# Earlier ctx, later masks and a new order of the first expert units in a hybrid block

### What is the reference?

```python
u  = modulate(rmsnorm(x, pre_mix_g), sh_a, sc_a)
uc = modulate(rmsnorm(ctx, pre_mix_g), csh_a, csc_a)
rq, rk, rv, rg, dq, dk, dv, gr, gd = split_cols(u @ w_in)   # the same of uc for keys and values
p_ret  = ...   # 4 heads: bidirectional retention, scores times decay masks gamma^|i-j|
p_diff = ...   # 8 heads: differential softmax attention
mix = (sigmoid(gr) * p_ret + sigmoid(gd) * p_diff) @ w_out
x = x + ga_a * rmsnorm(mix, post_mix_g)
f = modulate(rmsnorm(x, pre_ffn_g), sh_f, sc_f)
# PEER: 8 heads, 128 x 128 product keys, the best 16 of 16384 experts for each token and head
sc  = einsum(f @ w_q, sub_keys); s_fin, idx = top_k(...); g = softmax(s_fin)
act = gelu(einsum('td,ted->te', f, u_tab[idx]))
out = x + ga_f * rmsnorm(einsum('te,ted->td', g * act, v_tab[idx]), post_ffn_g)
```

### Which lines change?

In the start, ctx is loaded after the first two weight pieces; its sums, turns, modulation and split move behind those of x, the turns into head 0. Loops over retention heads are written out. The distance masks are made after tile 3 of a head (VectorE) and tile 4 (ScalarE). The mix is no longer copied from PSUM: ScalarE squares each half there with a running total, VectorE multiplies it by the gain into `f_sb`, and two fused operations replace parts of the residual. Turn, queries and scores of a tile become three functions set between parts of `mix`. Work of units 0 to 3 is placed anew.

```diff
-FIRST_TILE = (0, 1, 2, 4)
+FIRST_TILE = (0, 1, 2, 4, 5)
+TOPKS = [(((1, 0), (1, 1)), ((1, 2), (1, 3)), (), ()), (((2, 0), (2, 1)), ((2, 2), (2, 3)), (), ()),
+         (((3, 0), (3, 1)), ((3, 2), (3, 3)), (), ()),
+         (((4, 0), (4, 1)), ((4, 2), (4, 3)), ((5, 0), (5, 1)), ((5, 2), (5, 3)))]
+TOPKS += [tuple(((n + 2, g),) for g in range(4)) for n in range(4, UNITS - 2)] + [((),) * 6] * 2
...
 # loads
-        load(x_in[:, NT:NTA, :], ctx_v, "ld_ctx")
...
         ret_load(0, 1)
+        load(x_in[:, NT:NTA, :], ctx_v, "ld_ctx")
...
 # TensorE
-        for t in range(NT, NTA):
-            turn_x(t)
-        with pe.Fori(0, RH // 2) as i:
+        for i in range(RH // 2):
...
                 for u in range(NTA + NT):
-                    if u in FIRST_TILE:
+                    if h == 0 and u in (2, 3):
+                        turn_x(NT + u - 2)
+                    if h == 0 and u in FIRST_TILE:
                         pe.wait_ge(s("ut_split"), FIRST_TILE.index(u) + 1)
...
-        for i in range(3):
-            mix(i)
+        mix(0)
+        mix(1)
         keys_of(0, 6)
-        queries_of_tile(0)
-        for i in range(3, 6):
-            mix(i)
-        queries_of_tile(1)
-        mix(6)
+        mix(2, 0, 6)
+        turn_f(0)
+        mix(2, 6)
+        tile_queries(0)
+        mix(3, 0, 1)
+        tile_scores(0)
+        mix(3, 1)
+        mix(4)
+        mix(5)
+        turn_f(1)
+        mix(6, 0, 2)
+        tile_queries(1)
+        mix(6, 2, 3)
+        tile_scores(1)
...
 # TensorE, weighted_sum(n), behind row e
-                if n == 0:
-                    if e == 3:
-                        mix(7)
-                    elif e == 7:
-                        queries_of_tile(2)
-                    elif e == 11:
-                        queries_of_tile(3)
-                elif n == 1:
-                    if e in (5, 9):
-                        query_product(1, e // 9)
-                    elif e == 13:
+                if (n, e) == (0, 3):
+                    mix(6, 3)
+                elif (n, e) == (1, 3):
+                    mix(7)
+                elif (n, e) in ((0, 11), (1, 11)):
+                    turn_f(2 + n)
+                    tile_queries(2 + n)
+                    tile_scores(2 + n)
+                elif n == 2:
+                    if e in (7, 15):
+                        query_product(1, e // 15)
+                    if e == 15:
                         key_scores(1)
...
 # ScalarE
+        scale_u(0)
+        act.wait_ge(s("ret_w_1"), 16)
+        do(slots[1][2], slots[1][0]).then_inc(s("ret_first_hi"), 1)
+        scale_u(1)
+        act.wait_ge(s("ld_ctx"), 16)
+        act.drain()
+        x_sums(NT, NTA)
+        scale_u(2)
...
+                    if h == 0 and u in (1, 2):
+                        copy_x(NT + u - 1)
+                        scale_u(2 + u)
+                    if u == 4:
+                        masks()
...
-        def mix_copy(i):
+        def mix_square(i):
             t, n = MIX[i]
+            second = MIX[i][0] in [m[0] for m in MIX[:i]]
+            total = half_ss[:, 4 * second + t:4 * second + t + 1]
             act.wait_ge(s("mix"), i + 1)
-            do(f_sb[:, t, n * 512:(n + 1) * 512], ps[:, 4 + i % 2, :]).then_inc(s("mix_out"), 1)
-        def mix_sum(t):
+            if i >= 2:
+                act.drain()
+            do(square_b[:, i % 2 * 512:(i % 2 + 1) * 512], ps[:, 4 + i % 2, :], ACT.Square, accum_out=total)\
+                .then_inc(s("mix_summed"), 1)
             act.drain()
-            do(square_b, f_sb[:, t, :], ACT.Square, accum_out=ss[:, t:t + 1])
-            act.drain()
-            do(rms[:, t:t + 1], ss[:, t:t + 1], ACT.Sqrt, scale=1.0 / D, bias=eps_t).then_inc(s("mix_rms"), 1)
+            if second:
+                do(rms[:, t:t + 1], total, ACT.Sqrt, scale=1.0 / D, bias=half_ms[:, t:t + 1]).then_inc(s("mix_rms"), 1)
+            else:
+                do(half_ms[:, t:t + 1], total, ACT.Identity, scale=1.0 / D, bias=eps_t)
+        do(csig[:, 0:1], eps_t, ACT.Sqrt)
...
 # VectorE
+        split_u(0)
+        split_u(1)
+        dve.wait_ge(s("x_rms"), 2)
+        scale_x(NT, NTA)
+        split_u(2)
...
+                    if h == 0 and u in (1, 2):
+                        copy_x(NT + u - 1)
+                        split_u(2 + u)
+                    if u == 3:
+                        distances()
...
-        def residual_x1(t):
+        def mix_scale(i):
+            t, n = MIX[i]
+            dve.wait_ge(s("mix_summed"), i + 1)
+            half = slice(n * 512, (n + 1) * 512)
+            tt(f_sb[:, t, half], ps[:, 4 + i % 2, :], row_ga[:, half], ALU.mult).then_inc(s("mix_scaled"), 1)
+        def residual(t):
             dve.wait_ge(s("mix_rms"), t + 1)
             dve.reciprocal(rstd[:, t:t + 1], rms[:, t:t + 1])
             dve.drain()
-            stt(f_sb[:, t, :], f_sb[:, t, :], rstd[:, t:t + 1], row_ga, ALU.mult, ALU.mult)
-            dve.drain()
-            tt(x1[:, t, :], x1[:, t, :], f_sb[:, t, :], ALU.add).then_inc(s("x1_ready"), 1)
-        def residual_f(t):
+            stt(x1[:, t, :], f_sb[:, t, :], rstd[:, t:t + 1], x1[:, t, :], ALU.mult, ALU.add).then_inc(s("x1_ready"), 1)
+            dve.drain()
+            tt(f_sb[:, t, :], x1[:, t, :], row_af, ALU.mult)
             dve.wait_ge(s("x1_rms"), t + 1)
             dve.reciprocal(rstd[:, 4 + t:5 + t], rms[:, 4 + t:5 + t])
             dve.drain()
-            stt(f_sb[:, t, :], x1[:, t, :], rstd[:, 4 + t:5 + t], row_af, ALU.mult, ALU.mult)
-            dve.drain()
-            tt(f_sb[:, t, :], f_sb[:, t, :], row_bf, ALU.add).then_inc(s("f_ready"), 1)
+            stt(f_sb[:, t, :], f_sb[:, t, :], rstd[:, 4 + t:5 + t], row_bf, ALU.mult, ALU.add).then_inc(s("f_ready"), 1)
...
-        def first_unit():
-            dot_products(0, 0)
-            weights(0, 0)
-            topk(1)
-            dot_products(0, 1)
-            weights(0, 1)
-            residual_x1(2)
-            dot_products(0, 2)
-            residual_f(2)
-            weights(0, 2)
-            residual_x1(3)
-            dot_products(0, 3)
-            residual_f(3)
-            weights(0, 3)
         def unit(n):
             for g in range(len(GROUPS if n < UNITS - 1 else LAST_GROUPS)):
                 dot_products(n, g)
-                if n == 1:
-                    topk(2 + g // 2, 2 * (g % 2))
-                    topk(2 + g // 2, 2 * (g % 2) + 1)
-                elif n + 2 < UNITS:
-                    topk(n + 2, g)
+                if n >= 4:
+                    for m, part in TOPKS[n][g]:
+                        topk(m, part)
                 weights(n, g)
-                if g == 1:
+                if (n, g) == (0, 0):
+                    mix_scale(5)
+                if n < 4:
+                    for m, part in TOPKS[n][g]:
+                        topk(m, part)
+                if n < 2 and g in (1, 2):
+                    (mix_scale, residual)[g - 1](6 + n if g == 1 else 2 + n)
+                if g == 1 and n >= 1:
                     accumulate(n - 1)
...
-        residual_x1(0)
-        residual_f(0)
+        mix_scale(0)
+        mix_scale(1)
+        residual(0)
+        mix_scale(2)
         topk(0)
-        residual_x1(1)
-        residual_f(1)
-        first_unit()
-        for n in range(1, UNITS):
+        mix_scale(3)
+        residual(1)
+        mix_scale(4)
+        for n in range(UNITS):
             unit(n)
```

More of the change, by code:

```diff
@@ L251, in build @@
     assert at[0] <= 672, at[0]
+    half_ss, half_ms = ssq[:, 0:8], ssq[:, 8:12]
     rowsT = work[:, 0:P]
@@ L441, in turn_x @@
             if t >= 2:
-                pe.wait_ge(s("xt_act"), t - 1)
-                pe.wait_ge(s("xt_dve"), t - 1)
+                pe.wait_ge(s("xt_act"), t if t > NT else t - 1)
+                pe.wait_ge(s("xt_dve"), t if t > NT else t - 1)
+            first = 2 * (t % 2) if t < NT else 0
             for k in range(KT):
-                last = pe.transpose(ps[:, 2 * (t % 2) + k // 4, (k % 4) * P:(k % 4 + 1) * P],
+                last = pe.transpose(ps[:, first + k // 4, (k % 4) * P:(k % 4 + 1) * P],
                                     x_in[:, t, k * P:(k + 1) * P], ident)
@@ L484, in turn @@
                     pe.wait_ge(s("r_tfree"), 6 * h + t + 1)
-                    if t == 1 and b == 0:
-                        pe.wait_ge(s("xt_act"), NTA)
-                        pe.wait_ge(s("xt_dve"), NTA)
                     if t == 1:
@@ L695, in keys_of, with turn_f @@
             last.then_inc(s("keys_turned"), 1)
-        def queries_of_tile(t):
+        def turn_f(t):
             pe.wait_ge(s("f_ready"), t + 1)
-            if t == 2:
-                pe.wait_ge(s("mix_out"), 2 * NT)
             first = 0 if t < 2 else 4
+            if t >= 2:
+                pe.wait_ge(s("mix_scaled"), 5 + t)
             for k in range(KT):
@@ L706, in queries_of_tile, with tile_queries @@
             last.then_inc(s("f_turned"), 1)
+        def tile_queries(t):
```

(134 more changed lines are left out.)

### What does the profiler show before the change?

How to read it: one execution, slowest core, us unless ns; L and a number is a source line. 1 busy time by engine, 2 the same in 40 slices (tenths; PEclk the granted TensorE clock), 3 DMA queues, 4 the chain that set the end, 5 groups by cost and what they waited for, 6 DMA issues and landing times.

```text
span 2331.7 us, 24105 instructions
## 1 busy us (share of the span) xinstructions
PE 1985.6 (85%) x8169; PEld 1230.7 (53%) x8169; DVE 1368.0 (59%) x3068; ACT 599.0 (26%) x1422; POOL 815.8 (35%) x586
## 2 busy tenths in 40 slices
PE   4899989889977999899887887787787888887787
PEld 3688877778767999454333333343333333333332
DVE  4322224544447353377777777767767777777765
ACT  5111123333333231242221221222122221222223
POOL 0322232211112333134444444444444444444441
PEclk8999999999999999999999899999999999999998
DMA  7111112121211133289999999999999999999996
GB/s 297 55 38 53 45 71 101 64 81 63 81 73 55 37 109 114 108 354 374 422 421 421 421 415 422 421 399 421 422 398 421 413 420 422 409 404 421 422 421 277
DMA packets 87741, 628.75 MB, mean 270 GB/s; under 512 B 9856, under 2 KB 11744, under 8 KB 13536
## 3 DMA queue, kind: packets, MB, share of 16 engines
q0 software_dynamic: 73728, 536.90, 55.7%
q1 hardware_dynamic: 13920, 90.71, 10.4%
HBM read 625.48 MB, written 2.10 MB: 269 GB/s over the span
## 4 chain that ended last, share of the span: by engine, by line
PE 52%; DMA 30%; DVE 11%; ACT 3%; issue 2%; DVEq 2%; POOL 0%; SPq 0%; ACTq 0%
PE ps L771 13%; DMA region_ab<-in_peer_uv,wring 11%; PE ps L415 10%; DMA work<-in_peer_uv,wring 9%; PE ps L422 8%; PE ps L423 8%; PE ps L424 8%; DMA wring<-in_peer_uv,wring 5%; DMA region_u<-in_peer_uv,wring 2%; PE ps L572 2%; DMA region_ab<-in_ctx 1%; DVE region_ab L1500 1%; DVE work L1500 1%; PE ps L520 1%; PE ps L599 1%
## 5 line engine op out<-in xcount | busy, mean ns | idle before, releaser
L1577 POOL DMA_INDIRECT work<-in_peer_uv,wring x188 | 219.5, 1168 | 344.4 <-PE ps L771 265.9
L1577 POOL DMA_INDIRECT region_ab<-in_peer_uv,wring x186 | 212.9, 1145 | 262.3 <-PE ps L771 245.7
L1500 DVE CUSTOM_DVE_ANT_0 work<-work,region_z 128x1024 f32<-128x1024 f32 x188 | 228.3, 1225 | 125.0 <-DMA work<-in_peer_uv,wring 118.1
L1500 DVE CUSTOM_DVE_ANT_0 region_ab<-region_ab,region_z 128x1024 f32<-128x1024 f32 x186 | 225.5, 1225 | 114.5 <-DMA region_ab<-in_peer_uv,wring 107.5
L771 PE MATMUL ps<-work,wring 128*128 128x512 f32 x380 | 185.7, 638 | 38.7 <-ACT wring L800 38.7
L771 PE MATMUL ps<-region_ab,tables 128*128 128x512 f32 x380 | 183.0, 628 | 38.2 <-ACT tables L800 38.2
L771 PE MATMUL ps<-work,tables 128*128 128x512 f32 x372 | 178.4, 626 | 42.9 <-ACT tables L800 42.9
L800 ACT ACTIVATE wring<-wring 128x4 f32<-128x4 f32 (+2 forms) x162 | 33.6, 207 | 691.2 <-DVE wring L1500 690.6
L771 PE MATMUL ps<-region_ab,wring 128*128 128x512 f32 x364 | 177.2, 635 | 37.2 <-ACT wring L800 37.2
L422 PE MATMUL ps<-w_slots,u_hi 128*128 128x256 f32 (+1 forms) x416 | 144.7, 348 | 18.2 <-POOL w_slots L1616 6.6
L771 PEld LDWEIGHTS ps<-work,wring 128*128 128x128 f32 x380 | 76.2, 204 | 144.4 <-issue 118.5
(11 more groups left out here) (252 smaller groups left out, 3952.5 us busy)
## 6 DMA issues: line engine op xcount, KB each, us to landing
region_z<-in_w_mod SPq DMA_DIRECT2D x16, 1024.0 KB, 4.8
wring<-in_w_ret SPq DMA_DIRECT2D x8, 1024.0 KB, 6.7
region_z<-in_w_gate SPq DMA_DIRECT2D x8, 1024.0 KB, 4.8
region_ab<-in_w_branch SPq DMA_DIRECT2D x8, 1024.0 KB, 4.9
wring<-in_w_q SPq DMA_DIRECT2D x8, 1024.0 KB, 6.0
wring<-in_w_diff SPq DMA_DIRECT2D x4, 1536.0 KB, 8.5
tables<-in_w_diff SPq DMA_DIRECT2D x4, 1536.0 KB, 7.9
wring<-in_w_mod SPq DMA_DIRECT2D x2, 2048.0 KB, 14.9
```

The costliest lines, as they stand in the source:

```text
L1500: dve.tensor_tensor_reduce(rows, rows, f_sb[:, t, :], 1.0, 0.0, ALU.mult, ALU.add, dots[:, b, e:e + 1]).then_inc(s("dots_done"), 1)
L1577: pool.indirect_dma_start(out=slot[i % NSLOTS], out_offset=None, in_=peer_uv[:, :], in_offset=bass.IndirectOffsetOnAxis(ap=idxs[:, n % NT, ...
```

### How fast was the old version?

| what | value |
|---|---|
| median of 3 runs | 2337.62 us (2335.19 to 2338.83) |
| profiled execution, its own time | 2333.48 us |
| its span | 2331.7 us |
| busy: PE, DVE, POOL, ACT | 85%, 59%, 35%, 26% |
| gather queue (q0) | 73728 packets, 536.90 MB, 55.7% of 16 engines |
| GB/s in most slices from the 18th of 40 on | 421 |
| chain that ended last | PE 52%, DMA 30%, DVE 11%, ACT 3% |

### What was predicted before the run?

Bound by the expert-row gather from about 980 us (some 1275 us at 421 GB/s), by TensorE before. Start 11 to 12 us, gather start 6 and pause 6 make 24 us together: 2313 us, range 2302 to 2327.

### Faster or slower?

The edit saved 1.0% of the run time.

The changed kernel takes 2314.73 us (median of 4 runs, 2309.36 to 2316.80) against 2338.22 us (4 runs, 2335.19 to 2339.17): a ratio of 0.9898, 95% interval 0.9877 to 0.9919, so 23.5 us less.

What follows compares the result with a forecast made beforehand.

Steps and rivals of the forecast that it cites:

- The masks: Start, head 0: distance masks made after the fourth tile, so TensorE's 9.77 us wait behind VectorE goes.
- The first product 4 us sooner: Start: weights split and modulation made ahead of the ctx sums, TensorE's first matmul moves from 50.30 to about 46.
- The two ctx turns: Start: now standing between projections, they cost about 2 us back, leaving 11 to 12 us for the start.
- The mix to the first gather: Before the first gather: chain 4.5 us shorter, query products 5.51 to under 4; gather from 979.44 to near 973, 6 us.
- The pause: Early gather, 1020 to 1040: queries spread over units 0 and 1, behind sums, cost 0 to 3 us, not 7; 6 gained.
- The way to slower: Units 0 to 3: VectorE finds next rows late, slots dry by 9 us each, 36 lost, about 2349 us; slower 0.05.

### Why the total came out right, and which steps did not

The main cause of the 23.5 us is work taken off the path ahead of the first gather of expert rows; behind it the gather runs at about 421 GB/s and its stage grew in no run, so what was won ahead of it was kept. The time from the start to the first scores of retention head 0 fell from 111.5 to 99.4 us, and from the turns of the mixed heads, just ahead of w_out, to the first gather from 49.2 to 43.0 us; the gather's own stage fell from 1352.3 to 1347.6 us. The parts add up on the clock as well: masks made late alone, in the kernel before, took 2326.24 us against 2335.88 (ratio 0.9958), and the new residuals and order of units without the new start 2322.80 us (ratio 0.9943); 9.6 and 13.1 make 22.7 of 23.5 us. The 95% intervals of the two are wide, 6.5 to 13.1 us and 9.3 to 17.3 us. The new residuals were not run alone: that the 13.1 us are theirs follows only from the new order of units having made no difference (below).

- **The masks: right, with a part of the price not counted.** The step said that TensorE's wait of 9.77 us for VectorE's distance masks goes when they are made after the fourth tile, where VectorE has time to spare. Alone it is worth 9.6 us. In that kernel a wait of 2.28 us was left, and what made up for it was not in the sum: behind the long wait TensorE went on at a mean granted clock of 0.74 (between its levels of 1.2 and 2.4 GHz), behind the short one at 1.00, and from the first turn to the first scores it took 34.9 us in place of 37.7. Not seen either: the four mask operations took 8.82 us while GpSimd was splitting weights beside them, and 2.94 us in the new place.
- **The first product 4 us sooner: not in the profiled execution, seen in two others.** It was said to come at about 46 us, with ctx, the second input, loaded and summed later. It came at 50.19, as before at 50.30; two kernels with the same start, which differ from the changed one only in the placing of later work, showed 46.03 and 47.01. In the profiled execution TensorE had stood 3.17 us for weights, and the last modulation products, which all else there waits for, then ran at a granted clock of 0.50 (1.2 GHz); in the execution that reached 46.03 it had stood 2.00 us and they ran at 1.00. The two executions:

```profile
34.78 3.64 PE L438 MATMUL ps<-region_u,csil 128*32 128x512 f32 x16 [3.17 <-DMA region_u<-in_w_mod]
38.35 3.58 PE L466 MATMUL ps<-small_t,work 128*128 128x2 f32 x16
```

```profile
33.95 1.92 PE L438 MATMUL ps<-region_u,csil 128*32 128x512 f32 x16 [2.00 <-DMA region_u<-in_w_mod]
35.80 1.95 PE L466 MATMUL ps<-small_t,work 128*128 128x2 f32 x16
```

  The step left TensorE's clock out. That the start still came out at 12.1 us, against the 11 to 12 forecast, is luck: the 4 us were missing, and the uncounted faster run from the first turn on stood in for them. The two other kernels reached the first scores 16.7 and 15.8 us sooner than before. The two ctx turns, put at 2 us, cost about 1.4 (an estimate: from the first turn to the first scores the changed kernel took 36.2 us, and the kernel with the masks late alone 34.9). What the new place of ctx is worth in the median stays open: it was not run alone, and the masks, residuals and units leave 0.8 us for it, less than these runs resolve.
- **The mix to the first gather: right.** A copy, a table load and a full-width pass were to go from the chain to f, 4.5 us, and the queries to run at full clock, 6 us in all. The stage fell by 6.2 to 6.5 us in the four kernels that have the new residuals, and the query products from 5.51 to 3.73 us. One reading was loose: the 4.5 us were to come out of TensorE's wait before the turn of f, which was only 3.83 us long. That wait fell to 1.05 us, and four matmuls of the mix, 1.7 us, moved from ahead of the turn to behind it; together these are the 4.5.
- **The pause: its size nearly right, by luck as far as the runs show, and its reason wrong.** The step said that the early pause of the gather, with the queries spread over units 0 and 1 (a unit is 16 gathered rows for each token of one tile and head) and behind the sums, would cost 0 to 3 us in place of 7, 6 us gained. At the place it named, 1020 to 1040 us, the rate did rise from 246 to 386 GB/s, and the gather's stage shortened by 4.7 us. But the pause was moved, not removed: over 240 us, from 8 us behind its start on, the gather lost 15.4 us before and 13.7 after, now also at 1140 to 1200 us. VectorE stood 10.08 us in unit 3 for the scores of head 1, which the new order puts behind the last row of unit 2, and the gather fell to 349 to 376 GB/s. With the work of units 0 to 3 put back into the old order, all else kept, the kernel took 2314.06 us (ratio 0.9912 against 0.9898, intervals overlapping) and its gather lost 9.7 us. So the new order is not what gains here. Where the 4.7 us come from stays open. The four kernels with the new residuals spend 1344.1 to 1347.6 us in this stage, the two without them 1349.9 and 1352.3, and these two, with the same code there, already differ by 2.4 us. An earlier f of the last tile cannot be the reason in all four: it is turned 61.7 us behind the first gather before, 56.1 with the old order put back, and 93.7 in the changed kernel.
- **The way to slower did not come.** The slots were to run dry by 9 us in each of four units. The gather lost 13.7 us in all over 240 us, no more than the 15.4 of before.

What also stays open is what holds back the early gather in the rest. With the scores of head 1 moved forward the 10.08 us wait went, part of the late pause turned up 60 us earlier, the gather still lost 9.8 us, and the time did not change (ratio 0.9897).

### What carries over to other kernels?

Where one transfer at a nearly steady rate carries the second half of a kernel, look first at what stands ahead of its first packet: what was won there was kept to the end in every run here. Work on another engine that an in-order program puts well before its first need, as the masks stood here, is cheap to move. Reordering work inside the transfer's own stage is another matter: before counting a pause as gained, follow each engine's program to the next place where it waits for the work that was moved, for the pause may only change its place. And set a gain of a few microseconds against the executions' own spread: here a stretch with the same code took 818.7 us in one profile and 824.7 in another.

### What did the runs show of the hardware?

Operations of VectorE that work on SBUF alone stretched beside GpSimd by far more than their own length. A multiply of 128x640 float32 took 4.78 us while GpSimd's subtraction ran, and the same form 0.54 us right behind it; an add of 128x256, 0.43 us by itself, took 3.75 us in the kernel with the masks late alone. The timelines of GpSimd and then VectorE in the kernel before:

```profile
63.46 1.89 POOL L1585 CAST w_hi<-region_o 128x2048 fp32r<-128x2048 f32 x1 [63.01 <-DVE u_lo L1218]
65.58 4.60 POOL L1588 TENSOR_TENSOR w_lo<-region_o,w_hi 128x2048 fp32r<-128x2048 f32 x1 [0.23 <-issue]
```

```profile
65.75 4.78 DVE L1245 TENSOR_SCALAR tables<-tables,stat 128x640 f32<-128x640 f32 x1
70.45 0.54 DVE L1246 TENSOR_SCALAR work<-tables,stat 128x640 f32<-128x640 f32 x1
```

The subtraction ends at 65.58 + 4.60 = 70.18, and the multiply that started at 65.75 ends at 70.53, 0.35 us behind it. The Trainium skill, SBUF — State Buffer, section "SBUF: two separate sides", says that the port pair shared by the two engines is an exclusive lock, held for a whole instruction, so that the loser fully blocks. The trace agrees: the multiply ended just after GpSimd let go.

Not every operation stretched. With the masks late alone the subtraction ran from 66.35 to 70.95. Three products of VectorE that read one operand from PSUM ran inside it, from 66.58 to 67.40, in 0.42, 0.28 and 0.28 us, their length elsewhere too; the add behind them, with both operands in SBUF, is the one of 3.75 us and ended at 71.22. The changed kernel still has two such adds, of 1.38 and 2.50 us, beside the same two operations of GpSimd.
